# Last group's experts served last, and the tokens' final rows finished in tiles beside the last rounds

## The chip, the cores and the metric

The kernel runs on one core of a Trainium2 chip. The metric is the device time of the whole launch in microseconds (us). Engines are called by the names of the profile: PE (matrix products), DVE and ACT (elementwise work), POOL (here small roots and all indirect DMAs), SP (issues the plain DMAs). All data are fp32.

## The reference, cut to what matters

One decoder layer for 1024 prompt tokens and 8 decode tokens, 1032 rows of 1024 values. Attention and a recurrent branch give a residual row `x2` for each token. Then comes a mixture of experts: each token chooses one of 4 groups, and in it 2 of 8 experts; the outputs of the two are weighted and added to the residual, and a last RMSNorm follows:

```python
g_idx = jnp.argmax(lg, axis=-1)                                  # group, 1 of 4
le_sel = jnp.take_along_axis(le, g_idx[:, None, None], axis=1)[:, 0]
top_v, top_i = lax.top_k(softmax(le_sel), TOP_K)                 # 2 of the group's 8 experts
for g in range(N_GROUPS):
    hh = silu(x @ wg[g]) * (x @ wu[g]) * comb[:, g]              # 1024 -> 256, 8 experts
    y = y + hh @ wd[g]                                           # 256 -> 1024
out = rmsnorm(x2 + y, final_g)
```

A token thus uses experts of one group only. With the reference's own inputs the groups are chosen by 274, 263, 253 and 242 tokens. The counts of tokens of the 32 experts run from 41 to 98: experts 0 to 5 have at most 98, the largest of experts 6 to 23 are 81, 74, 74, 70, 70, 68, 68, 67, 67 and the nine others at most 61; experts 24 to 31 have 77, 73, 73, 62, 57, 54, 46, 42.

## The kernel before, in words

Up to about 450 us the kernel computes `x2` and the router. It writes three tables to HBM: `xtab` (the normed rows), `x2d` (the residual rows) and `rowlist`.

**Rounds.** The experts are put in an order `ordt` (by count, the first 6 fixed) and cut into strips of 32 rows: 4 strips for each of the first 6, 3 for the next 12, 2 for the last 14; 88 strips in all, and 4 strips make a round. So there are 22 rounds (`NU`), n = 0 to 21. The first rounds use one expert each, the last ones two. A round is, on PE, `round_gu` (gate and up products), `round_y` (down product) and `unit_hT` (a transpose between them); the order on PE is `round_gu(n+1)`, `round_y(n)`, `unit_hT(n+1)`. DVE runs, for each n in this order, `unit_h(n+1)`, `unit_y(n)` (the second half of the round's output out of PSUM into `yo`), `turn(n+3)` (transpose of gathered rows), and in some n small bookkeeping (`blocks_over`, `levels`, `table`). ACT does the tanh, the first half of the output and the copy of `hT`. POOL gathers a round's rows from `xtab` (`gather`, 4 indirect DMAs, four rounds ahead) and writes the output rows of each round to `ypair` in HBM (`spread_round`, one indirect DMA). `yo` has two buffers; the copy of round n waits until the spread of round n-2 has landed (`yo_out`).

**Weights.** SP loads for each expert 2 MB (`load_gu_at`) and 1 MB (`load_dn_at`), 7 buffers of each; a buffer is loaded again when the last round that reads it is done. SP's loads go in one queue (q1 of the profile), POOL's indirect DMAs in another (q0).

**The end.** When the last spread has landed (`g_free`), SP loads the two output rows of every token from `ypair` in 9 tiles of 128 tokens (1 MB each). For each tile: `add_y` on DVE adds the two weighted rows to one half of `x2`, PE adds them to the other half with diagonal matrices, ACT squares and sums, `total` on DVE, `root` on POOL, `finish` on DVE, and SP writes the tile to `y`. All `x2` rows were loaded before in one DMA of 4 MB. If some expert has more rows than its strips, `vtab` holds a count `nv` over 0 and further rounds run; with these counts `nv` is 0.

## Time and profile before

| | |
|---|---|
| median of 3 runs | 764.11 us (761.32 to 765.03) |
| profiled execution, its own time | 761.19 us |
| its span, first to last instruction | 759.4 us |
| around the span | 1.8 us |
| busy in the span: PE, DVE, ACT, POOL | 93%, 52%, 28%, 26% |
| HBM read, written | 154.27 MB, 25.78 MB |

The span is what the trace shows; the rest of the execution's time lies around it. A line such as L1705 is a line of the kernel, here the copy in `unit_y`. "Idle before" in a row is the time for which the engine stood still before the instruction, with what ended it.

### The profile page before, as it was taken

The page shows a single profiled execution, that of the slowest core. Times are in us where ns is not written, and L with a number is a line of the kernel's source. Part 1 is how long each engine was busy: PE and PEld are TensorE (multiplying, and loading weights), DVE is VectorE, ACT ScalarE, POOL GpSimd, SP SyncE. Part 2 cuts the span into 40 slices and gives each one's busy share as a digit, 9 for nine tenths or more (in the row PEclk, how much of TensorE's full clock was granted, in tenths as well). Part 3 has the DMA queues.
Part 4 walks back from the last instruction along what each step waited for, and adds up shares of the span by engine and source line. Part 5 has one row for each costly group of instructions (what it writes and reads, how often), then busy time and mean ns, then how long its engine had stood idle before and what let it go on. Part 6 is the DMA issues. An engine that isn't in the chain of part 4 may idle for free.

```text
span 759.4 us, 11121 instructions
## 1 busy us (share of the span) xinstructions
PE 705.4 (93%) x4071; PEld 346.7 (46%) x4071; DVE 397.6 (52%) x1107; ACT 213.3 (28%) x502; POOL 195.2 (26%) x208
## 2 busy tenths in 40 slices
PE   9999999999999999899999958999999999968575
PEld 6555555557666655455555542223222322212131
DVE  0777667774667664676565661343332333221358
ACT  3566645611551543311112110110111011100123
POOL 1011111010212423021111233755444544400111
PEclk9999999999999999999999958999999999999878
DMA  8911030040110013985221758899999999999897
GB/s 315 353 41 66 28 127 1 3 171 1 63 63 0 1 55 120 387 288 211 83 84 64 308 190 314 333 366 369 358 382 420 428 423 425 426 424 423 356 382 287
DMA packets 35544, 173.56 MB, mean 229 GB/s; under 512 B 6882, under 2 KB 13486, under 8 KB 25226
## 3 DMA queue, kind: packets, MB, share of 16 engines
q1 hardware_dynamic: 27058, 154.27, 51.6%
q0 software_dynamic: 8000, 17.24, 6.0%
q10 hardware_dynamic: 432, 1.34, 0.4%
q8 instruction: 32, 0.52, 0.3%
q14 instruction: 22, 0.18, 0.1%
HBM read 154.27 MB, written 25.78 MB: 237 GB/s over the span
## 4 chain that ended last, share of the span: by engine, by line
PE 65%; DVE 14%; DMA 9%; ACT 5%; issue 4%; SPq 1%; POOL 1%; DVEq 0%; POOLq 0%; ACTq 0%
PE PS L2190 17%; PE PS L2206 8%; PE PS L2009 6%; PE PS L2001 6%; PE PS L1987 4%; PE PS L1837 4%; DMA BIG<-in_wexp 4%; PE PS L1968 3%; DMA RD<-xtab,rot 2%; PE PS L1838 2%; PE PS L1957 2%; DVE RD L1225 2%; DMA BIG<-ypair 2%; PE PS L1821 2%; PE PS L2049 2%
## 5 line engine op out<-in xcount | busy, mean ns | idle before, releaser
L2190 PE MATMUL PS<-BIG,RD 128*32 128x512 f32 x1184 | 155.6, 619 | 10.7 <-issue 8.0
L881 POOL DMA_INDIRECT RD<-xtab,rot x84 | 85.2, 1014 | 39.1 <-issue 24.7
L2190 PEld LDWEIGHTS PS<-BIG,RD 128*32 128x32 f32 x1184 | 42.6, 114 | 98.7 <-issue 98.7
L2206 PE MATMUL PS<-BIG,RD 128*32 128x512 f32 x616 | 76.0, 592 | 2.2 <-issue 1.3
L1837 PE MATMUL PS<-BIG 128*128 128x512 f32 x128 | 66.1, 598 | 0.0
L1689 DVE SCALAR_TENSOR_TENSOR RD<-RD,PS 128x256 f32<-128x256 f32 x22 | 9.2, 416 | 103.4 <-ACT RD L1145 103.4
L778 POOL TENSOR_TENSOR stat<-stat,mhalf 128x1 f32<-128x1 f32 (+1 forms) x27 | 15.5, 577 | 185.3 <-DVE stat L1215 83.7
L2009 PE MATMUL PS<-BIG 128*128 128x512 f32 x128 | 59.5, 609 | 0.3 <-DVE xin L1488 0.3
L1711 DVE STREAM_TRANSPOSE RD<-RD 128x1024 f32<-128x1024 f32 x21 | 43.3, 2064 | 31.3 <-DMA RD<-xtab,rot 31.3
L2001 PE MATMUL PS<-BIG 128*128 128x512 f32 x128 | 58.2, 598 | 0.0
L1987 PE MATMUL PS<-BIG 128*128 128x344 f32 x192 | 57.3, 454 | 0.0
L900 POOL DMA_INDIRECT ypair<-RD,rot x22 | 23.0, 1044 | 117.0 <-DVE RD L1705 111.4
L1145 ACT ACTIVATE RD<-PS 128x256 f32<-128x256 f32 x22 | 8.5, 385 | 157.3 <-PE PS L2190 150.7
L1987 PEld LDWEIGHTS PS<-BIG 128*128 128x128 f32 x192 | 36.2, 190 | 18.7 <-issue 0.2
L2206 PEld LDWEIGHTS PS<-BIG,RD 128*32 128x32 f32 x616 | 21.8, 110 | 47.1 <-issue 47.1
L1968 PE MATMUL PS<-BIG 128*128 128x344 f32 x144 | 43.3, 452 | 0.0
L1705 DVE COPY RD<-PS 128x512 f32<-128x512 f32 x22 | 15.2, 691 | 48.9 <-PE PS L2206 48.9
L1225 DVE CUSTOM_DVE_ANT_0 RD<-PS,cst,sinkb 128x256 f32<-128x256 f32 x64 | 26.5, 479 | 23.4 <-PE PS L1821 23.4
L1838 PEld LDWEIGHTS PS<-BIG 128*128 128x128 f32 x128 | 24.3, 190 | 30.6 <-issue 30.6
L1838 PE MATMUL PS<-BIG 128*128 128x256 f32 x128 | 38.1, 379 | 0.0
L2009 PEld LDWEIGHTS PS<-BIG 128*128 128x128 f32 x128 | 24.1, 195 | 27.8 <-issue 27.1
L2001 PEld LDWEIGHTS PS<-BIG 128*128 128x128 f32 x128 | 23.6, 190 | 27.2 <-issue 27.0
(323 smaller groups left out, 1070.8 us busy)
## 6 DMA issues: line engine op xcount, KB each, us to landing
BIG<-in_wexp SPq DMA_DIRECT2D x26, 2048.0 KB, 10.0
BIG<-in_wexp SPq DMA_DIRECT2D x30, 1024.0 KB, 16.1
RD<-in_wexp SPq DMA_DIRECT2D x4, 2048.0 KB, 17.7
BIG<-ypair SPq DMA_DIRECT2D x8, 1024.0 KB, 8.8
xin<-in_x SPq DMA_DIRECT2D x13, 512.0 KB, 4.1
BIG<-in_wxy SPq DMA_DIRECT2D x4, 1024.0 KB, 4.8
xin<-in_wexp SPq DMA_DIRECT2D x4, 1024.0 KB, 13.0
BIG<-x2d SPq DMA_DIRECT2D x1, 4096.0 KB
```

Source lines behind the costliest of these rows:

```text
L881: pool.indirect_dma_start(xg[:, p3, j * CHUNK_D:(j + 1) * CHUNK_D], None, xtab.rearrange("t (q e) -> (t q) e", q=NQ), bass.IndirectOffsetO ...
L900: pool.indirect_dma_start(ypair, bass.IndirectOffsetOnAxis(pids_all[:, n:n + 1].bitcast(U32), 0), yo[:, n % 2, :], None, bounds_check=TOPK ...
L1225: V.tensor_tensor_reduce(E[:, q, 256 * i:256 * i + 256], PS[:, SBANK[q], 256 * i:256 * i + 256], mask, 1.0, sinkb[:, h:h + 1], ALU.add, AL ...
L1711: V.transpose(xgT[:, n % 2, :], xg[:, n % 3, :].rearrange("p (j c k) -> p j k c", j=PER_R, k=KD)).then_inc(xgd_ok, 1)
L1837: MM(PS[:, q, :], xk, wqkv[:, k, 0:ATTN], start=(k == 0), stop=(k == KD - 1))
L1838: o = MM(PS[:, kv, 0:2 * KV], xk, wqkv[:, k, ATTN:QKV], start=(k == 0), stop=(k == KD - 1))
L1968: o = MM(PS[:, c, 0:CHUNK], wxy[p][:, k, 0:P], xT_all[:, k, c * CHUNK:(c + 1) * CHUNK], start=(k == 0), stop=(k == KD - 1))
L1987: o = MM(PS[:, 3 + c, 0:CHUNK], wxy[p][:, k, P:2 * P], xT_all[:, k, c * CHUNK:(c + 1) * CHUNK], start=(k == 0), stop=(k == KD - 1))
L2001: MM(PS[:, a_bank(i, n), :], mT_all[:, k, t * P:(t + 1) * P], wout[:, k, 512 * n:512 * n + 512], start=(k == 0), stop=(k == NFT - 1))
L2009: o = MM(PS[:, 2 * n + 1, :], mT_all[:, NFT + k, t * P:(t + 1) * P], wout[:, NFT + k, 512 * n:512 * n + 512], start=(k == 0), stop=(k == N ...
L2190: o = MM(PS[own, 2 + p2, :], xgT[:, p2, at:at + STRIP], wgu[place_of(n, j) % NG][:, k * 512:(k + 1) * 512], start=(k == 0), stop=(k == KD ...
L2206: o = MM(PS[own, 5 + half, :], hT[:, p2, k, own], wdn[place_of(n, j) % ND][:, at:at + 512], start=(k == 0), stop=(k == KF - 1))
```

## The change

**Order of the experts.** The experts of the last group (24 to 31) get a key that puts them last. The strips become 6 x 4, 9 x 3, 9 x 2 (the first three groups, 69 strips) and 3 x 3, 5 x 2 (the last group): 88 strips, 22 rounds as before. From round 18 on only experts of the last group are served; the output rows of all other tokens are complete when the spread of round 17 has landed.

**Tiles by class.** The 790 tokens of the first three groups are put in 7 tiles (0 to 6, the last with 22 rows), the 242 "late" tokens in tiles 7 and 8. A list `clist` in HBM holds token and weights for each place (`classes`, `positions` on DVE, two small products on PE, 9 scatters `class_row` on POOL, loaded back as `cl` by ACT).

**Fetching the tiles.** POOL gathers `x2` rows (`tile_x`, 4 KB a row) and pairs of output rows (`tile_y`, 8 KB a row) into weight buffers that have come free, between the spreads of the last rounds. `ypair` is filled with zeros early, so that late tokens' missing rows read as zero.

**Last two rounds.** Rounds 20 and 21 (`KEPT`) are not written to `ypair`. Their rows stay in `yo`; PE adds them to tiles 7 and 8 with selection matrices `S` (`kept_rows`), and `tile_join` adds the result. From round 19 on ACT copies both halves of `yo`.

**Finishing.** A tile is `tile_add` (DVE, both whole rows), square (ACT), `tile_total` (DVE), `tile_root` (POOL), `tile_finish` (DVE), and `tile_out`, an indirect DMA of POOL to `y`. Tiles 5 and 6 are added up on PE. The old end is kept for `nv` over 0 alone; `flag` sends the kernel there too if the late tokens are more than 256 or the others more than 896.

```diff
-NFIX, NBIG, NSMALL = 6, 12, 14
-CAPS = [4] * NFIX + [3] * NBIG + [2] * NSMALL
+NFIX, NBIG, NSMALL = 6, 9, 9
+NEARLY = NFIX + NBIG + NSMALL
+LBIG = 3
+CAPS = [4] * NFIX + [3] * NBIG + [2] * NSMALL + [3] * LBIG + [2] * (NE - NEARLY - LBIG)
+R_LATE = sum(CAPS[0:NEARLY]) // PER_R
+KEPT = range(NU - 2, NU)
+SERVED = [0, 1, 2, 3, 7, 8, 4, 5, 6]
+ADDED = [0, 1, 2, 3, 4, 7, 8]
+ON_PE = [7, 8, 5, 6]
+WHOLE_PE = [5, 6]
...
+        rest = [wgu[s][:, 3072:4096] for s in (4, 5, 6, 0)]
+        tkx = [wgu[s][:, 2048:3072] for s in (4, 5, 6)] + rest[0:2] + [wgu[s][:, 2048:3072] for s in (0, 1)] + rest[2:4]
+        tky = [wgu[s][:, 0:2048] for s in (4, 5, 6)] + wdn[4:6] + [wgu[s][:, 0:2048] for s in (0, 1)]
+        tky += [wdn[6], xg[:, 1:3, :].rearrange("p a b -> p (a b)")]
...
+            pool.wait_ge(mem0, 8)
+            pool.dma_start(ypair[0:TOPK * SEQ, :].rearrange("(p n) d -> p n d", p=P),
+                           zeros.rearrange("p (o d) -> p o d", o=1).to_broadcast([P, TOPK * NPT, D_MODEL])).then_inc(lists_init, 16)
             pool.memset(sqacc, 0.0).then_inc(pool_done, 1)
...
+            def tile_x(k):
+
+                alone(pool)
+                pool.indirect_dma_start(tkx[k], None, x2d, token_of(k), bounds_check=TOKENS - 1, oob_is_err=False)\
+                    .then_inc(tile_in[min(k, NET)], 16)
+
+            def tile_y(k):
+
+                alone(pool)
+                pool.indirect_dma_start(tky[k], None, ypair.rearrange("(q two) d -> q (two d)", two=2), token_of(k),
+                                        bounds_check=TOKENS - 1, oob_is_err=False).then_inc(tile_in[min(k, NET)], 16)
+
+            def tile_out(k):
+
+                pool.wait_ge(ob_ok, SERVED.index(k) + 1 + OB_OK)
+                alone(pool)
+                pool.indirect_dma_start(a["y"], token_of(k), tkx[k], None,
+                                        bounds_check=TOKENS - 1, oob_is_err=False).then_inc(y_out, 16)
...
-            for n in range(1, NU):
+            for n in range(1, R_LATE + 1):
                 if n + 4 < NU:
                     gather(n + 4)
                 spread_round(n)
+                if 3 <= n < 6:
+                    for t in range(3 * (n - 3), 3 * (n - 2)):
+                        class_row(t)
+                if n == 7:
+                    for i in range(len(KEPT)):
+                        slot_places(i)
+            pool.wait_ge(gu_ps, last_round(25) + 1)
+            tile_x(0)
+            tile_x(3)
+            for p in range(2):
+                pool.wait_ge(yo_out[p], 16 * ((R_LATE + 2 - p) // 2))
+            tile_y(0)
+            pool.wait_ge(gu_ps, last_round(27) + 1)
+            for k in (1, 2):
+                tile_x(k)
+                tile_y(k)
+            spread_round(R_LATE + 1)
+            pool.wait_ge(y_ps, 2 * last_round(25) + 2)
+            tile_y(3)
+            tile_x(4)
+            pool.wait_ge(gu_ps, last_round(29) + 1)
+            for k in (5, 6):
+                tile_x(k)
+                tile_y(k)
+            tile_x(7)
+            tile_x(8)
+            spread_round(R_LATE + 2)
+            pool.wait_ge(y_ps, 2 * last_round(27) + 2)
+            tile_y(4)
+            for p in range(2):
+                pool.wait_ge(yo_out[p], 16 * ((KEPT[0] + 1 - p) // 2))
+            pool.wait_ge(xgd_ok, NU)
+            tile_y(7)
+            tile_y(8)
+            tile_root(0)
+            tile_root(1)
+            tile_out(0)
+            tile_out(1)
+            for i in range(2, NTL):
+                tile_root(SERVED[i])
+                if i >= 3:
+                    tile_out(SERVED[i - 1])
+            tile_out(SERVED[NTL - 1])
...
+            def classes():
+                V.memset(prow, NOQ)
+                V.memset(Lv[:, NT:], 0.0)
+                V.memset(Lp[:, 0:1], 0.0).then_inc(dve_done, dq.up())
+                V.tensor_tensor(Lv[:, 0:NT], gsel[:, :, N_GROUPS - 1], cst[:, K_VALID:K_VALID + NT], ALU.mult).then_inc(dve_done, dq.up())
+                for t in range(NT):
+                    dve.wait_ge(dve_done, dq.now())
+                    o = V.tensor_tensor(Lp[:, t + 1:t + 2], Lp[:, t:t + 1], Lv[:, t:t + 1], ALU.add)
+                    o.then_inc(*((dve_done, dq.up()) if t < NT - 1 else (cls_ok, 1)))
...
             for n in range(NU):
                 if n + 1 < NU:
                     unit_h(unit(n + 1))
-                unit_y(unit(n))
+                if n < R_LATE + 2:
+                    unit_y(unit(n))
                 if n + 3 < NU:
                     turn(n + 3)
+                if n == 0:
+                    classes()
                 if n == 1:
                     blocks_over()
+                    pair_rows((0, 1))
+                if n == 2:
+                    positions()
...
+                if n == R_LATE + 2:
+                    for i, k in enumerate(WHOLE_PE):
+                        for c in range(TOPK):
+                            V.tensor_scalar(dgx[:, i, c, :], ident, cl[:, k, 1 + c:2 + c], None, ALU.mult)
+                    for i in range(len(KEPT)):
+                        places(i)
+                    for k in (0, 1, 2):
+                        tile_add(k)
+            tile_add(3)
+            tile_total(0)
+            tile_total(1)
+            tile_finish(0)
+            tile_add(4)
+            tile_finish(1)
+            tile_total(2)
+            tile_add(7)
+            tile_finish(2)
+            tile_total(3)
+            tile_add(8)
+            tile_finish(3)
+            tile_join(7)
+            tile_join(8)
+            tile_total(7)
+            for i in range(5, NTL):
+                tile_total(SERVED[i])
+                tile_finish(SERVED[i - 1])
+            tile_finish(SERVED[NTL - 1])
...
+                if n == 1:
+                    pe.wait_ge(cls_ok, 1 + CLS_OK)
+                    MM(PS[:, 0, 256:256 + NT + 1], upper, Lv, start=True, stop=False)
+                    MM(PS[:, 0, 256:256 + NT + 1], ones[:, :], Lp, start=False, stop=True).then_inc(cpos_ps, 1)
...
+            for i in range(len(KEPT)):
+                kept_rows(i)
...
     order = NE - 1 - np.arange(NE) + np.maximum(NFIX - np.arange(NE), 0) * (1 << 20)
+    order = order - (np.arange(NE) >= NEARLY) * (1 << 20)
```

## Rows read from the trace of the kernel before

**Rows 1.** Busy time, clock and DMA by stretches of the expert stage and end.

```profile
core 0: us, PE busy (x) PEld busy (x) DVE busy (x) ACT busy (x) POOL busy (x), PEclk, DMA share, GB/s
520.00:540.00 20.00, 20.00 (x190) 6.04 (x182) 7.11 (x12) 2.35 (x5) 8.82 (x9) 1.00 0.97 378
...
660.00:680.00 20.00, 14.06 (x118) 4.17 (x114) 4.29 (x6) 1.74 (x4) 1.59 (x2) 0.91 1.02 430
...
710.00:720.00 10.00, 3.20 (x32) 0.93 (x24) 4.91 (x20) 0.60 (x1) 2.24 (x2) 0.77 0.87 356
720.00:730.00 10.00, 3.69 (x6) 1.69 (x7) 2.82 (x4) 0.00 (x0) 0.10 (x1) 0.54 0.76 302
...
740.00:750.00 10.00, 8.83 (x20) 3.25 (x18) 9.81 (x19) 3.89 (x12) 2.17 (x4) 1.00 0.99 378
```

**Rows 2.** Chain that ended last: start us, us, engine and line.

```profile
487.06 2.10 DVE RD L1711
490.41 7.00 PE PS L2190 x64
497.41 3.43 PE PS L2206 x32
...
681.89 27.59 DMA BIG<-in_wexp
709.56 3.67 PE PS L2206 x32
714.87 6.29 DMA ypair<-RD,rot
```

**Rows 3.** DMA queues, 684 to 685 us: packets, MB, share; issues with us to landing.

```profile
q1 hardware_dynamic: 53, 0.41, 96.7%
...
ypair<-RD,rot POOLq DMA_INDIRECT x1, 8.2
```

**Rows 4.** DMA queues, 688 to 689 us.

```profile
q1 hardware_dynamic: 34, 0.27, 63.8%
q0 software_dynamic: 35, 0.14, 34.8%
```

**Rows 5.** DMA queues, 707 to 708 us.

```profile
q1 hardware_dynamic: 91, 0.43, 102.6%
```

**Rows 6.** Instructions of DVE in time, around 487 us.

```profile
487.06 2.10 DVE L1711 STREAM_TRANSPOSE RD<-RD 128x1024 f32<-128x1024 f32 x1 [7.57 <-DMA RD<-xtab,rot]
489.07 0.39 DVE L1689 SCALAR_TENSOR_TENSOR RD<-RD,PS 128x256 f32<-128x256 f32 x1
```

**Rows 7.** Groups by line and shape: count | busy us, mean ns | idle before.

```profile
L900 POOL DMA_INDIRECT ypair<-RD,rot x22 | 23.0, 1044 | 117.0 <-DVE RD L1705 111.4 <-issue 5.6
...
L1505 DVE SCALAR_TENSOR_TENSOR RD<-xin,stat,RD 128x1024 f32<-128x1024 f32 x5 | 6.4, 1282 | 2.7 <-POOL stat L778 2.7
...
L778 POOL TENSOR_TENSOR stat<-stat,mhalf 128x1 f32 x9 | 5.2, 576 | 28.6 <-DVE stat L1789 28.6
...
L1488 DVE SCALAR_TENSOR_TENSOR BIG<-PS,stat,RD 128x512 f32<-128x512 f32 x6 | 4.5, 750 | 0.2
...
L2056 PE MATMUL PS<-RD,cst 128*128 128x32 f32 x18 | 3.3, 266 | 3.0 <-DVE RD L1555 3.0
...
L1565 DVE TENSOR_TENSOR RD<-RD 128x1 f32<-128x1 f32 x9 | 2.5, 283 | 0.3
```

**Rows 8.** Instructions of POOL in time, 60 to 330 us.

```profile
64.97 0.77 POOL L804 DMA_DIRECT2D rowlist<-RD  x1
...
199.71 1.05 POOL L818 TENSOR_SCALAR RD<-RD 128x1032 f32<-128x1032 f32 x1 [37.59 <-ACT RD L1060]
```

**Rows 9.** Instructions of POOL in time, end of the kernel.

```profile
732.28 0.84 POOL L778 TENSOR_TENSOR stat<-stat,mhalf 128x1 f32 x1 [10.91 <-DVE stat L1789]
```

**Rows 10.** Instructions of DVE in time, end of the kernel.

```profile
731.96 0.75 DVE L1773 SCALAR_TENSOR_TENSOR BIG<-BIG,comb 128x512 f32<-128x512 f32 x1
...
756.34 0.73 DVE L1784 SCALAR_TENSOR_TENSOR RD<-BIG,stat,cst 8x512 f32<-8x512 f32 x1
```

More of the change, by code:

```diff
@@ L271, in build @@
         eg = RD.cut(4)
-        ohg = RD.cut(4)
         lem = RD.cut(N_PER_GROUP, N_GROUPS)
@@ L495, in build @@
         X3P_PS = NPT
+        cls_ok = th_ok
+        CLS_OK = NFT
+        cpos_ps = sqrt_ok
+        CPOS_PS = NFT
+        ptab_out = a_ok
+        PTAB_OUT = NFT
+        csc = scat[0]
+        CSC = 160
+        cl_in = out_ok
+        CL_IN = NFT
+        qw_in = scat[1]
+        QW_IN = 128
+        S_ok = es_ok
+        S_OK = NPT
+        X3_GEN = len(ADDED)
+        x3_ok = vd_ok
+        X3_OK = NPT
+        var3_ok = x_var
+        VAR3_OK = NT
+        rs3_ok = x_rstd
+        RS3_OK = NT
+        ob_ok = y2_ok
+        OB_OK = NFT
+        tile_in = [sem("tile_in%d" % i) for i in range(4)] + [scat[0], scat[1], xg_in[1], xg_in[2]]
+        TILE_IN = [0, 0, 0, 0, CSC + 16 * NT, QW_IN + 16 * len(KEPT), 448, 448]
+        y_out = tile_in[0]
+        Y_OUT = 32
         XG0 = PER_R * len(range(0, NU, 3)) - (PER_R - 1)
@@ L776, in _ @@
             pool.memset(blank, NOROW).then_inc(gm0, 1)
+            pool.memset(zeros, 0.0).then_inc(mem0, 1)
             def root(out, var, signal):
@@ L1683, in _, with runs @@
             V.memset(jnk32, 0.0).then_inc(cnt_ok, 1)
+            def runs(j):
+                left = list(range(R_BIG, NU))
+                col = {n: NE * strip(n, j)[1] + strip(n, j)[0] for n in left}
+                while left:
+                    n = left[0]
+                    best = [n]
+                    for d in (1, 2, 3):
+                        if n + d in left:
+                            own, step = [n, n + d], col[n + d] - col[n]
+                            while own[-1] + d in left and col[own[-1] + d] - col[own[-1]] == step:
+                                own.append(own[-1] + d)
+                            if step > 0 and len(own) > len(best):
+                                best = own
+                    left = [m for m in left if m not in best]
+                    d = best[1] - n if len(best) > 1 else 1
+                    step = col[best[1]] - col[n] if len(best) > 1 else 1
+                    yield slice(n, best[-1] + 1, d), slice(col[n], col[best[-1]] + 1, step)
@@ L1797, in _, with add_y @@
[L1797 to L1808 removed]
+                def add_y(t):
+                    dve.wait_ge(yp_in[t], 16 + YP_IN[t])
+                    x2 = x2_all[:, t, HALF:]
+                    V.scalar_tensor_tensor(x2, yp[t][:, HALF:D_MODEL], comb[:, t, 0:1], x2, ALU.mult, ALU.add).then_inc(dve_done, dq.up())
+                    dve.wait_ge(dve_done, dq.now())
+                    V.scalar_tensor_tensor(x2, yp[t][:, D_MODEL + HALF:], comb[:, t, 1:2], x2, ALU.mult, ALU.add).then_inc(x3_ok, 1)
@@ new lines, in total @@
+                def total(t):
+                    dve.wait_ge(ss3_ok, 2 * t + 3 + NTL)
+                    V.scalar_tensor_tensor(ss3[:, t:t + 1], ss3[:, t:t + 1], D_MODEL * EPS, ss3b[:, t:t + 1], ALU.add, ALU.add)\
+                        .then_inc(var3_ok, 1)
+                dve.wait_ge(g_free, 2)
+                for t in range(NT):
+                    for k in range(TOPK):
+                        o = V.tensor_scalar(dgc[:, t, k, :], ident, comb[:, t, k:k + 1], None, ALU.mult)
+                o.then_inc(diag_ok, 1)
@@ L1811, in _ @@
+                dve.wait_ge(x2_in, 32 + X2_IN)
+                add_y(0)
+                add_y(1)
+                total(0)
+                for t in range(NT):
+                    if t + 2 < NT:
+                        add_y(t + 2)
+                    if t + 1 < NT:
+                        total(t + 1)
+                    finish(t)
+                dve.wait_ge(vtab_ok, 1)
         @block.tensor
@@ L2241, in unit_y, with kept_rows @@
                     o.then_inc(y_ps, 1)
+            def kept_rows(i):
+                n = KEPT[i]
+                pe.wait_ge(yoa_ok, n + 2)
+                pe.wait_ge(yod_ok, n + 2)
+                for j in range(NLT):
+                    for half in range(2):
+                        o = MM(PS[:, t_banks[NET + j][half], :], S[i][:, j * P:(j + 1) * P], yo[:, n % 2, 512 * half:512 * half + 512],
+                               start=(i == 0), stop=(i == len(KEPT) - 1))
+                    if i == len(KEPT) - 1:
+                        o.then_inc(x3p_ps, 1)
             pe.wait_ge(xg_in[0], 16)
```

351 lines of the change are left out of this document (247 added, 104 removed).

## The prediction

> **What bounds the kernel now.** I read the page first (its DMA line and the PE line of the 40 slices), then the stretches of the expert stage, the chain that ended last, the DMA queues in stretches of 1 us, and DVE and POOL in order of time. The reader is to see three phases. Until about 550 us PE is the bound: a round is 7.0 us of gate and up products and 3.4 us of down products [rows 2], with some 0.4 us of transposes 10.8 us, and PE is busy in all 20 us of a 20 us stretch while the DMAs move 378 GB/s [rows 1]. Late rounds use up to two experts each, 6 MB in 10.8 us, more than the queues deliver, so later, as from 660 us, PE stands still at times (14.06 busy of 20) at 430 GB/s [rows 1]; the last weights land at 681.9 + 27.6 = 709.5 us and round 21 can do its down product only then [rows 2]. The third phase, 709.5 to 759.4, is the end proper: 3.7 us of PE, the last copies, 6.3 us until the last spread has landed [rows 2], then the load of the pairs of rows, a stretch at 302 GB/s with PE and DVE nearly idle, then tiles at the pace of DVE, 9.81 busy of 10 us, and of DMA, 378 GB/s [rows 1]. Unused DMA capacity after 709.5 is what the change can win: against 430 GB/s, 1.7 us in 710 to 720, 3.0 in 720 to 730, 1.2 in 740 to 750 and what follows the last load.
>
> **The change part by part.** Each term is in the profiled execution's time.
>
> *Zeros in `ypair`, lists, semaphores.* 8.4 MB of zeros are written from about 161 us. POOL then has nothing to do for 37.6 us [rows 8]. A POOL DMA of 128 pieces takes 0.77 us to issue [rows 8]; 2048 pieces cost between that and 16 x 0.77 = 12.3 us, the transfer 8.4 MB at 430 GB/s, 20 us. Both end inside the 37.6 us: nothing; without that cover up to 20. The copies into `pids_all` leave a place where DVE waits for a gather anyway and go to rounds 1 and 3: 25 copies, 12 and 13 at a time, of about 0.2 us each, after a `turn`, when DVE has some 4 us before the next `unit_h`. Nothing too, and nothing gained. In rounds 3 to 5 POOL issues 3 more DMAs of 1.04 + 0.3 us beside its five [rows 7], 10.7 of 10.8 us: just hidden.
>
> *Round 0.* `classes` is not hidden. The chain runs from the gather's landing (7.6 us of idle DVE) through the transpose of 487.06 us, and `unit_h(2)` stands right behind that transpose on DVE, at 489.07; PE waits for it until 490.4 [rows 2, 6]. In the change 13 DVE instructions come between, 9 of them each waiting for the one before. By the similar one-column addition, 0.28 us each, at most 3.5 [rows 7]; with 0.1 us each, 1.3. I take 2.6. PE does two more small products in round 1, each two passes of 0.27 us [rows 7] with their weight loads: 0.9. PE has no slack there and a weight buffer is released only by a finished round, so the whole phase moves by 3.5 us (bounds 1.3 to 4.9). At the DMA bound that is 3.5 x 378/430 = 3.1 us [rows 1].
>
> *Order of experts and strips.* The same 32 x 3 MB of gate, up and down blocks come in the same number of rounds. Experts 16 to 24 of the order are wanted up to a round earlier, so PE waits more in rounds 15 to 18, but rounds 20 and 21 need what they needed. Nothing at 709.5.
>
> *Fetching tiles.* Before, 12.7 MB of `x2` and pairs went after the last weights. Now POOL's queue holds them beside the weights. Alone, queue q1 sends 53 packets in 1 us; with a spread active 34 go from q1 and 35 from q0, and the sum stays 410 GB/s or so [rows 3, 4]. Thus a tile DMA does not use idle capacity: it takes every second packet from the weights. In front of `spread_round(19)` stand all of `x2` (1032 rows of 4 KB, 4.2 MB) and the pairs of tiles 0, 1, 2, 3, 5, 6 (662 rows of 8 KB, 5.4 MB): 9.65 MB, at 430 GB/s 22.4 us. The page "DMA: Bandwidth & Descriptors" of the Trainium skill, section "Queues, rings and completion order", states that each engine alternates between its queues packet by packet; the row's 34 to 35 agrees, and it is the rule that speaks against this change. Without the change the data had left the queue some 3 us before 709.5: at 707 us the packets are already 4.7 KB on average, those of the `x2` rows, no longer 8 KB [rows 5]. So spread 19 lands at 709.5 - 3.0 + 22.4 + 3.1 = 732.0 us, with or without the weights behind it, since bytes decide (bounds: 0 to -4 for the 3.0; 22 to 24 for the 22.4).
>
> A spread issued into the backlog lands after 8.2 us, one of 384 KB [rows 3]. The Trainium skill's page "DMA: Bandwidth & Descriptors", section "Anatomy of one DMA — SWDGE (gpsimd) path", gives 2 us and the bytes at 436 GB/s; that would be 2.9 us here, and by it the spread would land some 5 us earlier, the sum 5 us shorter. The trace contradicts it under load, and I do not use it.
>
> *What waits for spread 19.* POOL waits for it before `tile_y(7)`, and behind that wait stand in POOL's order `tile_y(8)`, all `tile_root` and all `tile_out`. DVE's `tile_finish(0)` waits for the root, and behind it stand all other adds, joins and finishes of DVE. So although tiles 0 to 3 have been fetched, no tile is finished before POOL is free: 732.0 + 2 x 1.35 for the two issues + 0.6 for the root [rows 7] = 735.3 us.
>
> *DVE from there.* 7 finishes of a whole tile at 1.28 (9.0), tiles 5 and 6 from PSUM at 4 x 0.75 (3.0), `tile_add` of 4, 7, 8 at 2 x 1.28 each (7.7), joins 4 x 0.75 (3.0), 7 totals at 0.15 (1.1) [rows 7]: 23.8 us. Before, DVE added only half a row (1.5 us a tile), since PE had the other half; now both halves of seven tiles are DVE's. After `tile_join(8)` the order is a chain of square, total, root, finish over three engines; I add 3.5 us for its handoffs (bounds 0 to 7). A root of 0.58 took 0.84 us when it fell on an addition of DVE with two inputs in SBUF [rows 7, 9, 10], so 0.3 a time is in that. The page "GPSIMD Engine Reference" of the Trainium skill, section "Key points", says that POOL shares its SBUF interfaces with such DVE instructions. That agrees; if each of the last five roots waited out a whole 1.28 us, 5 us more would follow. PE's `kept_rows`, 8 products, end before DVE comes to the joins: hidden. Last finish: 735.3 + 23.8 + 3.5 = 762.6.
>
> *The last write.* 0.3 + 1.04 us to issue on POOL, and landing: before, from the end of DVE's last instruction (757.1) to 759.4, 2.3 us, with a plain DMA [rows 10]. 3.6, bounds 2.3 to 6. End: **766.2 us**, against 759.4: +6.8.
>
> The profiled execution took 761.19 us with its span of 759.4, and its median stands at 764.11, 2.9 higher. I add 6.8 to each: 768.0 for a profiled execution of this kind, **771 us** for the median. The bounds together: -2 to +19, so 762 to 783 for this case; with less extreme mixes 763 to 781.
>
> **Rivals.**
> (a) *The tile reads cost nothing beside the weights* (faster). If both queues together moved more than one, the weights would still land at 709.5 and spread 19 about 716. POOL free at 719, DVE's 27.3 us and 3.6: 750, with the 3.1 us of round 0 753; median 755 to 758. For it: the stretch of 720 to 730 at 302 GB/s shows time to win. Against: 0.41 MB in 1 us with both queues active (0.27 + 0.14), 0.41 MB with one [rows 3, 4]. It decides from about 500 GB/s on in 670 to 720 us. 0.13.
> (b) *The costs cancel* (no change). The terms are right, but DVE absorbs `classes`, and the handoffs hide: 766.2 - 3.1 - 3.5 = 759.6, median 761 to 767. 0.27.
> (c) *The spreads hold up the last rounds* (slower still). The copy of round 20 waits for spread 18, which stands behind the `x` and `y` of tiles 1 and 2 in q0, 3 MB at half rate, 14 us. If it lands after the weights, `unit_hT(21)` and round 21's products come after 732, `kept_rows` after 740 and the joins wait: +5, 776 in the median. For it: one queue, strictly in order. Against: by my count spread 18 lands near 719, before the last weights at about 724. 0.15.
> (d) *The change doesn't do it*: `flag` or an overfull expert sends the kernel to the old end. The inputs' counts (242 late, 790 others; largest experts 81 and 77 of 96, tenth 61 and fourth 62 of 64) exclude it; it would cost the whole old end, over 50 us. 0.01.
>
> **How the numbers follow.** The forecast itself has 0.44. A measurement of this kernel tells changes from 0.5%, 3.8 us. Faster: most of (a), 0.13. Within: (b) and the low edge of the forecast, 0.29. Slower: the rest, 0.58. The 8-in-10 range takes in (b), the upper part of (a) and (c): 757 to 780.
>
> **What the profile would show.** `unit_h(2)` near 491.7 rather than 489.1. The last weights near 724 at an unchanged 420 to 430 GB/s, PE more idle from 660 to 725 than before. POOL's wait ahead of `tile_y(7)` ended by a spread near 732; the first `tile_finish` at about 736 and then DVE busy over 85%. Tile 6 last, out near 766. The prediction is wrong if the first finish comes before 725 (queues, the spread's place), if the last weights land before 715 (sharing), or if DVE needs less than 22 or more than 32 us from the first finish to the last.

## The result

| | this kernel | before, same chip |
|---|---|---|
| median | 776.31 us (774.73 to 777.3, 4 runs) | 762.72 us (757.14 to 765.03, 4 runs) |
| ratio | 1.0194, 95% interval 1.0163 to 1.0225 | |
| span of the profiled execution | 775.5 us | 759.4 us |

The change makes the kernel 1.9% slower: 13.6 us in the medians, 16.1 in the two profiled spans. The forecast was 771.0 in 757 to 780, with 0.58 on slower. The direction and the mechanism held; the sum was 9.3 us short in the spans and 5.3 in the medians.

The stretches of the expert stage and of the end first. Columns: stretch, length, then busy time of PE, PEld, DVE, ACT, POOL with their instructions, the granted clock, the DMA share and GB/s.

```profile
480.00:500.00 20.00, 17.89 (x151) 5.60 (x154) 9.48 (x39) 1.75 (x4) 15.43 (x16) 0.91 0.94 365
500.00:520.00 20.00, 20.00 (x186) 6.05 (x182) 9.35 (x32) 2.73 (x6) 7.34 (x8) 1.00 0.86 320
...
660.00:680.00 20.00, 18.20 (x160) 5.54 (x156) 6.18 (x6) 2.35 (x5) 6.95 (x7) 0.96 1.01 426
680.00:700.00 20.00, 12.25 (x94) 3.30 (x90) 3.53 (x4) 1.37 (x3) 7.19 (x8) 0.74 1.01 422
...
730.00:740.00 10.00, 9.59 (x36) 3.40 (x29) 0.00 (x0) 2.98 (x5) 1.89 (x2) 0.83 0.76 289
740.00:750.00 10.00, 10.00 (x25) 4.49 (x24) 8.09 (x8) 0.29 (x2) 4.41 (x6) 1.00 0.74 290
750.00:760.00 10.00, 2.19 (x6) 0.64 (x4) 8.48 (x13) 4.04 (x9) 5.60 (x5) 0.86 0.17 68
760.00:770.00 10.00, 0.00 (x0) 0.00 (x0) 5.53 (x8) 1.94 (x8) 7.78 (x8) 0.50 0.48 197
```

Beside [rows 1]: with tile reads in the queues the rate in 660 to 700 us is the same 422 to 426 GB/s, and PE is busy for 12.25 of 20 us in 680 to 700 (16.69 before), but for 18.20 in 660 to 680 (14.06 before). In 730 to 740 DVE does nothing at all. What moved by then is told by the DMA totals, here of the kernel before from 480 to 709.5 us (its last weights) and of this one from 480 to 736.96 (its spread 19).

```profile
DMA packets 14246, 92.42 MB, mean 403 GB/s; under 512 B 3243, under 2 KB 3539, under 8 KB 7776
```

```profile
DMA packets 17036, 102.13 MB, mean 397 GB/s; under 512 B 4520, under 2 KB 4816, under 8 KB 9777
```

The chain that ended last, from the last spread on: start, us, what.

```profile
713.62 23.34 DMA ypair<-RD,rot
...
737.80 1.00 POOL BIG L997
738.80 0.31 issue
739.11 1.00 POOL RD L997
740.13 0.59 POOL stat L841
740.75 1.29 DVE BIG L2048
...
769.69 1.08 POOLq L1096
```

This is the forecast's chain link for link: spread 19 is issued at 713.62, lands at 736.96, and only then come the two reads, the root and the first finish. Four instructions of DVE in time:

```profile
490.02 1.72 DVE L1909 TENSOR_TENSOR wr<-wr 128x1 f32<-128x1 f32 x9
491.66 0.41 DVE L1955 SCALAR_TENSOR_TENSOR RD<-RD,PS 128x256 f32<-128x256 f32 x1
...
746.90 1.36 DVE L2020 SCALAR_TENSOR_TENSOR BIG<-BIG,wr 128x1024 f32<-128x1024 f32 x1 [1.09 <-DMA RD<-ypair,wr]
...
768.20 0.74 DVE L2053 SCALAR_TENSOR_TENSOR BIG<-PS,stat,cst 128x512 f32<-128x512 f32 x1
```

The first pair is `classes` and `unit_h(2)` behind it, at 491.66 where it was at 489.07 [rows 6]. The row of 746.90 is the addition of tile 7, which waits for the last rows to be read. In the kernel before the last full tile of pairs landed at 739.19 + 8.16 = 747.4 us, as its chain shows (the 8 rows of the last tile follow, and nothing waits for them):

```profile
739.19 8.16 DMA BIG<-ypair
```

So the reads of the end are over at the same time in both kernels. Before, DVE's last instruction then began at 756.34 [rows 10], here at 768.20: 9.7 us and 22.0 us of work behind the last read. And PE, around the last weights and in round 3:

```profile
492.58 0.44 PE L2578 MATMUL PS<-cst,RD 128*128 128x128 f32 x2 [2.10 <-DVE RD L1958]
...
493.30 8.77 PE L2541 MATMUL PS<-RD 128*32 128x512 f32 x64
...
728.84 5.34 PE L2557 MATMUL PS<-BIG,RD 128*32 128x512 f32 x32 [3.20 <-DMA BIG<-in_wexp]
```

### The profile page after: what moved, and what is told of

Its sections match the earlier page's. It is cut to its first block, busy times and chain, and to the rows that moved or that the text cites. A ratio compares the mean times of both kernels' runs of the same rounds, so it can differ in the third digit from the quotient of the medians.

```text
span 775.5 us, 11146 instructions
## 1 busy us (share of the span) xinstructions
PE 704.9 (91%) x4061; PEld 346.7 (45%) x4061; DVE 405.0 (52%) x1131; ACT 213.5 (28%) x491; POOL 238.5 (31%) x247
## 4 chain that ended last, share of the span: by engine, by line
PE 60%; DVE 14%; DMA 10%; issue 7%; ACT 4%; POOL 3%; SPq 1%; POOLq 0%; DVEq 0%; ACTq 0%
PE PS L2541 15%; PE PS L2557 8%; PE PS L2360 6%; PE PS L2352 5%; PE PS L2338 4%; PE PS L2188 4%; DMA BIG<-in_wexp 4%; PE PS L2319 3%; DMA ypair<-RD,rot 3%; DMA RD<-xtab,rot 2%; PE PS L2189 2%; PE PS L2308 2%; DVE RD L1422 2%; PE PS L2172 2%; PE PS L2400 1%
## 5 line engine op out<-in xcount | busy, mean ns | idle before, releaser
L2541 PE MATMUL PS<-BIG,RD 128*32 128x512 f32 x1184 | 153.0, 609 | 3.3 <-DVE RD L1977 2.2
L2557 PE MATMUL PS<-BIG,RD 128*32 128x512 f32 x608 | 83.0, 639 | 21.3 <-issue 18.1
L841 POOL TENSOR_TENSOR stat<-stat,mhalf 128x1 f32<-128x1 f32 x27 | 17.2, 639 | 161.2 <-DVE stat L1412 83.0
L2338 PEld LDWEIGHTS PS<-BIG 128*128 128x128 f32 x192 | 36.2, 190 | 18.7 <-issue 0.2
L2541 PE MATMUL PS<-RD 128*32 128x512 f32 x224 | 44.3, 627 | 0.0
L1971 DVE COPY RD<-PS 128x512 f32<-128x512 f32 x19 | 13.1, 691 | 57.0 <-PE PS L2557 57.0
L969 POOL DMA_INDIRECT ypair<-RD,rot x20 | 20.6, 1028 | 72.7 <-DVE RD L1971 69.0
L2189 PEld LDWEIGHTS PS<-BIG 128*128 128x128 f32 x128 | 24.3, 190 | 30.6 <-issue 30.6
L2360 PEld LDWEIGHTS PS<-BIG 128*128 128x128 f32 x128 | 24.1, 194 | 27.8 <-issue 27.1
## 6 DMA issues: line engine op xcount, KB each, us to landing
ypair<-RD POOLq DMA_DIRECT2D x1, 8192.0 KB, 22.3
xin<-in_wexp SPq DMA_DIRECT2D x4, 1024.0 KB, 14.7
```

Source lines behind the costliest of these rows:

```text
L969: pool.indirect_dma_start(ypair, bass.IndirectOffsetOnAxis(pids_all[:, n:n + 1].bitcast(U32), 0), yo[:, n % 2, :], None, bounds_check=TOPK ...
L2189: o = MM(PS[:, kv, 0:2 * KV], xk, wqkv[:, k, ATTN:QKV], start=(k == 0), stop=(k == KD - 1))
L2338: o = MM(PS[:, 3 + c, 0:CHUNK], wxy[p][:, k, P:2 * P], xT_all[:, k, c * CHUNK:(c + 1) * CHUNK], start=(k == 0), stop=(k == KD - 1))
L2360: o = MM(PS[:, 2 * n + 1, :], mT_all[:, NFT + k, t * P:(t + 1) * P], wout[:, NFT + k, 512 * n:512 * n + 512], start=(k == 0), stop=(k == N ...
L2541: o = MM(PS[own, 2 + p2, :], xgT[:, p2, at:at + STRIP], wgu[place_of(n, j) % NG][:, k * 512:(k + 1) * 512], start=(k == 0), stop=(k == KD ...
L2557: o = MM(PS[own, 5 + half, :], hT[:, p2, k, own], wdn[place_of(n, j) % ND][:, at:at + 512], start=(k == 0), stop=(k == KF - 1))
```

## The experiments

Each is an edit of the changed kernel. All medians are in us; the kernel before stood at 763.07, 763.02, 762.43 and 762.65 in the four groups of runs that were made together (the first four, the next three, the next three, the last two). The groups ran on different chips; where a difference across groups comes out otherwise by the ratios than by the medians, both are given. Only `e1` to `e4` were planned at the start: the other eight follow from what the traces of those before them showed.

**The classes ahead of the turn** (`e1_classes_early`). In DVE's loop:

```diff
+                if n == 0:
+                    classes()
                 if n + 3 < NU:
                     turn(n + 3)
-                if n == 0:
-                    classes()
```

> One edit: classes() stands before turn(3) in round 0, where DVE idles for a gather. Theory (the work behind the transpose delays unit_h(2), PE goes cold, and a shift of PE at 490 us is a shift of every weight buffer's release): unit_h(2) 1.9 us earlier than in the changed kernel, gate products of round 3 back to 7.0 us from 8.7, so PE 3.6 us earlier from 505 us on, and 3 us (0.4%) off the end, 772.5 in the span of 775.5. Rival (the early shift is swallowed, since the DMAs are the bound later): same end within 1 us, last weights still land at 728.8.

Median 773.28 (771.7 to 775.43), ratio 1.0156 (1.0123 to 1.019): 3.0 less than the change. Its rows of DVE and of PE:

```profile
484.66 2.08 DVE L1977 STREAM_TRANSPOSE RD<-RD 128x1024 f32<-128x1024 f32 x1 [5.62 <-DMA RD<-xtab,rot]
486.67 0.38 DVE L1955 SCALAR_TENSOR_TENSOR RD<-RD,PS 128x256 f32<-128x256 f32 x1
```

```profile
488.28 7.07 PE L2541 MATMUL PS<-RD 128*32 128x512 f32 x64
```

`unit_h(2)` follows its transpose at once, the clock stays at its upper level and the products of round 3 take 7.07 us, not 8.77. (All of this lies some 3.3 us earlier than in the change before the edit can act: the products of round 2 began at 476.66, in the change at 479.97. So the two spans don't price the edit, and I go by the medians.) The term of round 0 was priced at 3.1 us. Two later pairs of kernels that differ in it show 3.7 (with the tail of `e5`; 2.4 by the ratios) and, together with another edit, 1.5 (2.1 by the ratios).

**Tile reads without bytes** (`e2_no_tile_bytes`). `tile_x` and `tile_y` issue the same DMAs, but only the row of token 0 is fetched; the rest of each tile is left as it lay on chip.

```diff
-  ... token_of(k), bounds_check=TOKENS - 1, ...
+  ... token_of(k), bounds_check=0, ...
```

> Leaves out the fetched rows: tile_x and tile_y are issued and waited for as before, but only token 0's row is in bounds, so hardly a byte moves. Theory (bytes beside the weights decide): 9.65 MB less ahead of spread 19, so the last weights land at 713 instead of 728.8, spread 19 at about 716 instead of 737, first finish at 720, and the end at 720 + 28 for DVE + 6 = 754 to 757. Rival (POOL's issues, the order of the last rounds or PE's clock hold the end): the last weights stay after 722 and the end after 765.

One execution: 759.24, span 757.5, so this figure carries the whole scatter of single executions. The bytes are worth 18.0 us in the spans. The forecast's two terms for them made 22.4 - 3.0 = 19.4. POOL and DVE in that run:

```profile
718.41 1.07 POOL L997 DMA_INDIRECT BIG<-ypair,wr  x1 [1.74 <-issue]
```

```profile
723.08 1.27 DVE L2048 SCALAR_TENSOR_TENSOR BIG<-BIG,stat,cst 128x1024 f32<-128x1024 f32 x1
...
749.81 0.74 DVE L2053 SCALAR_TENSOR_TENSOR BIG<-PS,stat,cst 128x512 f32<-128x512 f32 x1
```

Spread 19, issued at 714.33, when the weights are over, has landed by 718.4 instead of taking 23.3 us, and the first finish comes 17.7 us earlier. But DVE needs 723.08 to 750.55, 27.5 us, from the first finish to the last, as in the change (28.2). So this is also the bound of what the idea can give as it is written: with all tile reads free, 757.5 against 759.4 before.

**The spread ahead of the tiles** (`e3_spread_first`). The spread overtakes 2.8 MB of reads in POOL's queue (392 rows of 4 KB and 150 of 8 KB).

```diff
+            spread_round(R_LATE + 2)
             for k in (5, 6):
                 tile_x(k)
                 tile_y(k)
             tile_x(7)
             tile_x(8)
-            spread_round(R_LATE + 2)
```

> One edit: spread 19 stands ahead of the six tile DMAs of tiles 5 to 8 in POOL's queue. Theory (a landing in a strictly ordered queue is late by the bytes ahead of it): spread 19 lands about 727 instead of 737, tile_y(7) is issued at 728 instead of 737.8, the DMA gap of 730 to 741 us closes; the first finish is at about 731, but DVE then waits for tile 4 to land near 738 to 740, so the end gains only 4 to 6 us (0.6%). Rival (POOL being held is the whole loss): the end gains the full 10 us. Rival 2 (DVE's chain is all): no gain.

Median 774.55 (774.29 to 776.11), ratio 1.0163 (1.0136 to 1.0189): 1.8 less, not 4 to 6. The spread does land 6.9 us earlier (POOL goes on at 730.86, was 737.80) and the first finish is 6.9 us earlier too. Then:

```profile
733.81 1.28 DVE L2048 SCALAR_TENSOR_TENSOR BIG<-BIG,stat,cst 128x1024 f32<-128x1024 f32 x1 [3.38 <-POOL stat L841]
740.43 1.28 DVE L2020 SCALAR_TENSOR_TENSOR BIG<-xin,wr,BIG 128x1024 f32<-128x1024 f32 x1 [5.33 <-DMA xin<-ypair,wr]
...
745.30 1.28 DVE L2020 SCALAR_TENSOR_TENSOR BIG<-BIG,wr 128x1024 f32<-128x1024 f32 x1 [1.01 <-DMA RD<-ypair,wr]
```

DVE has one finish to do and stands still again, now for the rows of tile 4. Their read is issued behind the spread in both kernels, and the reads of tiles 5 to 8 that the spread has overtaken now stand between the two. The last rows (DVE's wait ahead of tile 7 is for those of tiles 7 and 8 together) land at 745.3 instead of 746.9. The bytes are the same, and behind the last of them the same work is left.

**Two roots ahead of the wait** (`e4_roots_first`).

```diff
+            tile_root(0)
+            tile_root(1)
             for p in range(2):
                 pool.wait_ge(yo_out[p], 16 * ((KEPT[0] + 1 - p) // 2))
             pool.wait_ge(xgd_ok, NU)
             tile_y(7)
             tile_y(8)
-            tile_root(0)
-            tile_root(1)
```

> One edit: the roots of tiles 0 and 1 stand ahead of POOL's wait for spread 19. Theory: the first finish is at about 730 instead of 740.75, but tile_add(4) behind it on DVE waits for its rows until about 740, so only the 1.3 us of the first finish and little more is gained: the end 1 to 2 us earlier, within 0.3%. Rival (the held root is what makes the end late): 5 us or more.

Median 776.97 (775.81 to 778.08), ratio 1.02 (1.0169 to 1.0232): nothing gained. Here the order of DVE is the reason:

```profile
727.05 1.27 DVE L2048 SCALAR_TENSOR_TENSOR BIG<-BIG,stat,cst 128x1024 f32<-128x1024 f32 x1
737.56 1.28 DVE L2020 SCALAR_TENSOR_TENSOR BIG<-xin,wr,BIG 128x1024 f32<-128x1024 f32 x1 [9.23 <-DMA xin<-ypair,wr]
```

Tile 0 is finished 13.7 us earlier, and next in DVE's order is the addition of tile 4, whose rows are not there. The idle time has only moved.

**Another order of the tail** (`e5_tail_order`, `e6_tail_and_classes`). With the spread ahead:

```diff
-SERVED = [0, 1, 2, 3, 7, 8, 4, 5, 6]
+SERVED = [0, 1, 2, 3, 5, 6, 4, 7, 8]
 # PE: tiles 5 and 6 ahead of kept_rows
 # ACT: square(0) to square(3) in round 20, ahead of round 21's copies
 # DVE: add 3, total 0, 1, finish 0, 1, total 2, 3, finish 2, 3,
 #      total 5, 6, finish 5, 6, add 4, add 7, total 4, join 7, add 8,
 #      total 7, join 8, finish 4, total 8, finish 7, 8
 # POOL: root 0, 1 ahead of the wait for spread 19 (as in e4), the rest to match
```

> The run with spread 19 ahead, and besides the order of the tail changed: tiles 0 to 3 are finished while the rest is fetched, PE does the whole tiles 5 and 6 before the kept rows, and they are finished before tile 4; tiles 4, 7 and 8, the last to be fetched, come last. Nothing is fetched later or earlier and no instruction is added. In the run with only the spread ahead the last reads landed at 745.3 us and 23.0 us of DVE, roots and writes stood behind them, because four finishes, the joins and the finishes of tiles 4, 5, 6, 7, 8 were still to do. Theory 1 (the bytes set when the last read lands, and what decides is how much work stands behind it): the last reads land at 745 again, behind them only adds of 7 and 8, joins, three finishes: last finish near 757, span near 764, median about 765. Rival (the tail is a chain of handoffs of some 28 us from POOL's release on, in whatever order; as with no tile bytes, where it was 27.5 us): first finish at 734 plus 28 plus 6, span 768 or more and median above 769.

> The run before and the classes of round 0 set ahead of the turn of round 3. If the two gains add (3 us in the median for the classes alone), median 762 and span 761: no longer told from the kernel before. If the classes' gain was only one of clock, it is within 1 us of the run before.

`e5`: median 773.09 (768.99 to 774.97), ratio 1.0122 (1.0071 to 1.0173), span 773.2. By the number the rival's. Its reason was another than the rival's, though:

```profile
742.20 0.18 DVE L2047 SCALAR_TENSOR_TENSOR stat<-stat 128x1 f32<-128x1 f32 x1 [2.59 <-ACT junk L1352]
747.35 0.16 DVE L2047 SCALAR_TENSOR_TENSOR stat<-stat 128x1 f32<-128x1 f32 x1 [4.97 <-ACT junk L1352]
...
764.63 1.28 DVE L2057 SCALAR_TENSOR_TENSOR BIG<-BIG,stat,cst 128x1024 f32<-128x1024 f32 x1 [1.54 <-POOL stat L841]
```

I had left out what PE needs for a whole tile, 5.2 us. Tiles 5 and 6 are squared at 742 and 747, and DVE waited there with tile 4, already landed, next in line. `e6`: median 769.37 (766.13 to 770.51), ratio 1.0091 (1.0059 to 1.0123): 3.7 less in the medians, 2.4 by the ratios, whose intervals overlap. That is in line with a gain of the classes that adds, but does not prove it; the 762 that I expected stood on an `e5` of 765.

**DVE kept full** (`e9_dve_full`). PE has its old order again, and DVE:

```diff
-SERVED = [0, 1, 2, 3, 7, 8, 4, 5, 6]
+SERVED = [0, 1, 2, 3, 4, 5, 7, 6, 8]
 # DVE: add 3, total 0, 1, finish 0, 1, total 2, 3, finish 2, 3, add 4,
 #      total 4, finish 4, add 7, total 5, join 7, finish 5, add 8,
 #      total 7, join 8, total 6, finish 7, total 8, finish 6, 8
 # POOL: all roots behind the wait for spread 19 again, order to match
```

> The run with another order of the tail again, since that one left DVE idle for 2.6 and 5.0 us waiting for PE's tiles 5 and 6 while tiles 4, 7 and 8 had landed. Here PE has its old order (kept rows, then tiles 5 and 6), tiles 0 to 3 are finished while the rest is fetched, then 4, 5, 7, 6, 8. Theory 1 (the last read near 745, some 15 us of DVE behind it without a gap, if the order lets it): last finish near 760, span near 767, median near 768, 5 less than the last order. Rival (bound by handoffs): as the last order, span 773.

Median 766.91 (765.58 to 772.98, 9 runs), ratio 1.0067 (1.0041 to 1.0094): 6.2 less than `e5` (4.2 by the ratios, whose intervals overlap) and 7.6 less than `e3` (7.3 by the ratios, intervals apart). From `e3` it differs by the order of DVE's and POOL's instructions alone (and ACT's squares), from `e5` by PE's too. Theory 1 held. Its trace shows which gaps were left:

```profile
741.03 2.48 DVE L2057 SCALAR_TENSOR_TENSOR BIG<-BIG,stat,cst 128x1024 f32<-128x1024 f32 x2 [2.19 <-POOL stat L841]
...
747.30 0.15 DVE L2050 TENSOR_SCALAR stat<-stat 128x1 f32<-128x1 f32 x1 [1.27 <-ACT junk L1347]
748.14 1.28 DVE L2057 SCALAR_TENSOR_TENSOR BIG<-BIG,stat,cst 128x1024 f32<-128x1024 f32 x1 [0.69 <-POOL stat L841]
```

**The last write** (`e7_last_write_plain`, `e8_wait_behind_branch`, `e11_wait_on_sp`). From the end of DVE's last finish to the end of the span are 6.6 us in the change, 2.3 before. Three edits, each alone:

```diff
 # e7: the tile served last, written plainly to a scratch tensor
-            tile_out(SERVED[NTL - 1])
+            sp.wait_ge(ob_ok, NTL + OB_OK)
+            sp.dma_start(x2d[0:P, :], tkx[SERVED[NTL - 1]]).then_inc(smo_out, 16)
 # e8: POOL waits for the writes behind its branch
-            pool.wait_ge(y_out, 16 * NTL + Y_OUT)
             with pool.If(nv > 0):
+                pool.wait_ge(y_out, 16 * NTL + Y_OUT)
                 ...
+            pool.wait_ge(y_out, 16 * NTL + Y_OUT)
 # e11: SP waits for them instead, at its own end
+            sp.wait_ge(y_out, 16 * NTL + Y_OUT)
```

> The changed kernel, with only the write of the tile served last (6) made a plain DMA on SP, to a scratch tensor instead of scattered rows of the output (those rows of the output are left out). In the changed kernel 6.6 us lie between the end of DVE's last finish and the end of the span, 2.3 before. Theory 1 (a scattered write through POOL costs this: issue after the one before, then its own preparation and landing): 3 to 4 us less, span near 772, median near 773. Rival (what ends last is the write of tile 5, issued 1.6 us earlier and of more rows, or the wait for all nine): less than 1.5 us gained.

> The changed kernel with one line moved: POOL waits for the last writes of the output behind its closing branch and no longer ahead of it. In the changed kernel the last data move before 773.0 and the span ends at 775.5; before, the last data move before 759.4, where the span ends. With a plain last write (the run before) the same 2.5 us or so stayed. Theory 1 (behind the wait POOL still jumps over the part for the general path, and that costs the 2 to 2.5 us, among it the fetch of the code it jumps to): span 773 to 773.5, median 2 to 2.5 us less, near 774. Rival (the 2.5 us are the acknowledgement of a scattered write, which takes as long wherever the wait stands): same as the changed kernel, 776.

> The changed kernel with the wait for the last writes of the output taken from POOL to SP, which has nothing else left. In the changed kernel the last scattered write is issued on POOL at 769.83, its last data move before 773.0, and the span ends at 775.5; moving the wait behind the branch changed nothing of that. Theory 1 (what follows is POOL's own closing work of some 2.5 us, which begins only when POOL's last wait is over; before, POOL was long done and SP ended with the landing): 2 us or more gained, median 774 or less, and in the profile the end of DVE's last finish to the end of the span 4.5 us or less (6.6 in the changed kernel as profiled). Rival (the scattered write's landing itself is reported 2.5 us after its data): no gain, 776, the 6.6 us as they are.

| | median | ratio, interval | span | end of POOL's last issue to end of span |
|---|---|---|---|---|
| the change | 776.31 | 1.0194 (1.0163 to 1.0225) | 775.5 | 4.7 |
| `e7` | 777.27 | 1.0219 (1.0165 to 1.0274) | 773.0 | 6.8 |
| `e8` | 775.06 | 1.0171 (1.0135 to 1.0208) | 778.1 | 5.0 |
| `e11` | 775.55 | 1.0164 (1.0128 to 1.0201) | 769.2 | 3.4 |

The last issues, of `e8` and of `e11`, and the plain write of `e7`:

```profile
772.13 0.96 POOL L1004 DMA_INDIRECT out_y<-BIG,wr  x1 [0.54 <-issue]
```

```profile
764.88 0.96 POOL L1005 DMA_INDIRECT out_y<-BIG,wr  x1 [0.54 <-issue]
```

```profile
765.93 0.33 SPq L788 DMA_DIRECT2D x2d<-BIG  x1
```

No median moved by more than it scatters. In `e7` the plain write is issued at DVE's last end and has landed 4.8 us later, at 770.7, beside the writes in front of it; the span ends at 773.0, so the kind of the last write is not the cost. `e8` speaks against the branch: 5.0 us lie behind its last issue, where 2 us less were expected. `e11` has 1.3 us less behind the last issue, and the last kernel below shows 3.5 there. The profiled execution of `e11` was also the fastest of six (spans 769.2 to 775.3); 4.9 of the 6.3 us between its span and the change's were there before the products of round 2 began (475.09, in the change 479.97). Of the 3.0 us by which I had the last write too short, 0.6 is the wait for the issue in front (tile 5's ends at 769.29) and 1.3, in spans, POOL's waiting in place of SP's; what POOL does in them no trace shows. 1.1 stay open.

**All of it** (`e10_all_four`, `e12_all_fuller`). `e10` is `e9` with the edits of `e1` and `e8`. `e12` is `e9` with those of `e1` and `e11`, and DVE's order without the gaps seen in `e9` (POOL's roots to match):

```diff
 # DVE: add 3, total 0, 1, 2, 3, finish 0, 1, 2, 3, add 4, add 7,
 #      total 4, 5, join 7, finish 4, 5, add 8, total 7, join 8,
 #      total 6, finish 7, total 8, finish 6, 8
```

> The run before with the classes ahead of the turn and the wait behind the branch. If the gains add (3 to 4.4 us and 2 us), span 761, median 762: no longer told from the kernel before, 763. If the classes' gain does not carry, median 766.

> The run with all four parts, with this wait in place of the other and two gaps of DVE taken out: the totals of tiles 2 and 3 before the first finish (their roots cost a gap of 2.1 us) and tile 7 added ahead of tile 4's total (gaps of 1.3 and 0.7 us). If the end is DVE's work behind the last read: 3 us less than the 765.4 of that run, and 2 more if the wait moves the end, so 760 to 762. If the last reads bind again (add of tile 7 waiting), 764.

`e10`: median 765.39 (760.03 to 769.81, 12 runs), ratio 1.004 (1.0013 to 1.0068); expected 762. Of the 4.9 us expected 1.5 came (2.1 by the ratios). `e12`: median 762.94 (758.71 to 767.96, 12 runs), ratio 1.0003 (0.997 to 1.0036), span 762.2: 13.4 us less than the change (14.6 by the ratios), level with the kernel before. In its trace the last reads bind again, the case for which 764 was expected:

```profile
736.91 1.28 DVE L2030 SCALAR_TENSOR_TENSOR BIG<-xin,wr,BIG 128x1024 f32<-128x1024 f32 x1 [1.93 <-DMA xin<-ypair,wr]
...
741.77 1.28 DVE L2030 SCALAR_TENSOR_TENSOR BIG<-BIG,wr 128x1024 f32<-128x1024 f32 x1 [2.26 <-DMA RD<-ypair,wr]
...
755.21 1.28 DVE L2058 SCALAR_TENSOR_TENSOR BIG<-BIG,stat,cst 128x1024 f32<-128x1024 f32 x1
```

From 741.77 to its end at 756.49 DVE stands still for some 0.4 us in all, so this order has nothing left to give behind the last read. No version that reads its tiles was faster than the kernel before.

## Why the prediction was right in kind and short in size

| step, in spans | forecast | measured | off |
|---|---|---|---|
| spread 19 lands | 732.0 | 736.96 | +5.0 |
| from there to the first finish | 3.3 | 3.8 | +0.5 |
| first finish to the last one's end | 27.3 | 28.2 | +0.9 |
| to the end of the span | 3.6 | 6.6 | +3.0 |
| end | 766.2 | 775.5 | +9.3 |

*Zeros and lists.* Right: the zeros went out in 22.3 us inside POOL's idle time, and the three more DMAs a round are hidden (the gate products of rounds 4 and 5 lie 10.80 us apart in both kernels).

*Round 0.* Right in place; the size came out near by luck. `unit_h(2)` came at 491.66 (forecast 491.7), 2.6 us later than before as priced, but 0.6 of that was there already (the transpose in front began at 487.70, before at 487.06); `classes` itself cost 1.95, its nine dependent additions 1.72. The two products put the gate products off by 0.35 us, forecast 0.9. What I did not have: PE stood still for 2.10 us (0.43 before), and its products of round 3 then took 8.77 us instead of 7.07. The granted clock over them, in stretches of 2 us (last columns: clock, DMA share, GB/s):

```profile
492.00:494.00 2.00, 1.42 (x14) 0.98 (x18) 1.09 (x3) 0.38 (x1) 1.70 (x2) 1.00 0.96 406
494.00:496.00 2.00, 2.00 (x16) 0.55 (x12) 1.22 (x1) 0.00 (x0) 1.39 (x3) 0.60 0.97 402
496.00:498.00 2.00, 2.00 (x12) 0.42 (x8) 1.83 (x11) 0.00 (x0) 1.70 (x2) 0.55 0.96 373
498.00:500.00 2.00, 2.00 (x24) 0.65 (x20) 0.92 (x12) 0.00 (x0) 1.39 (x3) 1.00 0.58 195
```

Between 494 and 498 it is mostly the lower of its two levels, 1.2 GHz of 2.4; in `e1`, where PE stood still for 0.39 us, it stays at the upper one. But such a pause does not always bring the fall. In `e3`, with `classes` where the change has it:

```profile
494.63 0.44 PE L2578 MATMUL PS<-cst,RD 128*128 128x128 f32 x2 [2.50 <-DVE RD L1958]
...
495.35 7.07 PE L2541 MATMUL PS<-RD 128*32 128x512 f32 x64
```

In the nine profiled executions with this place of `classes` PE stood still for 1.95 to 2.50 us; in six the products of round 3 took 8.38 to 9.78 us, in three (`e3`, `e5`, `e7`) 7.07. With the classes ahead (`e1`, `e6`, `e10`, `e12`) the pause is 0.39 to 0.59 us and they always took 7.07. What decides between the two after the longer pause stays open.

Round 4 started 4.7 us later than before, but 0.9 of that was there when the products of round 2 began (479.97, before 479.03). So 3.7 us, forecast 3.5: 1.7 of pause, 0.35 of products and 1.7 of clock in place of 2.6 and 0.9. In bytes: 345 GB/s in 480 to 560 us against 364 (361 in `e1`), 1.5 MB fewer, 3.6 us at 425 GB/s, where the sum had 3.1. `e1` gives back 3.0 in the median.

*The tiles' bytes.* The step that set the result, and right as a mechanism: 422 to 426 GB/s in the late stage whatever stands in the queues, weights late, and `e2` shows 18.0 us for the bytes. As a term it was mis-sized. Between 480 us and the landing 9.71 MB more were moved than by 709.5 in the kernel before, not 8.4 (9.65 less the 1.3 of the term -3.0): 22.8 us at 425 GB/s, not 19.4. With the 3.6 of round 0 that is 26.4 of the 27.5 us between 709.5 and 736.96. The other 1.1 lie at the end: from 728.84, when the weights are over, to 736.96 the queue moved 2.97 MB, 366 GB/s, and at 425 that is 7.0 us of the 8.1. The weights followed: 728.84 where I had named 724 as the sign. The bytes of the queues tell most of the 1.3 MB too. Pairs of tile 4, issued behind spread 19, had in part moved before it had landed: after 736.96 POOL's queue moved 6.44 MB, where the pairs of tiles 4, 7 and 8 and all output rows make 7.26, so 0.8 MB. 0.4 MB more of the weights fell behind 480 us. The term of -3.0 itself was near: after 709.5 SP's queue of the kernel before moved 15.73 MB, where `x2`, pairs and output rows make 16.91, so 1.2 MB of `x2` had moved, not 1.3.

One reading in the prediction was wrong without touching the sum: the 8.2 us of [rows 3] are not a landing from a backlog in POOL's queue. That spread, issued at 683.38, had weights beside it in the other queue, but POOL had issued nothing for 17.3 us before it. No term uses the figure either; the landing of spread 19 is reckoned by bytes, so a shorter landing time would not have made the sum 5 us shorter.

*What waits for spread 19.* Right, row by row. `e3` shortens this wait and `e4` takes the roots out of it; they gain 1.8 us and nothing, so it is not what costs: DVE's next tile had not been read either. It does hold up the last reads: between 736.96 and 746.9 only 2.72 MB moved, 273 GB/s, since POOL's queue ran dry before `tile_y(7)` was issued. In `e12`, with spread 19 ahead, it is 406 GB/s from that issue to the last landing, which comes at 741.8.

*DVE from there.* Right within 0.9 us, but by two misses that offset: DVE worked 22.1 us of the 28.2 (forecast 23.8) and stood still for 6.1, of which 1.1 for the last reads and 5.0 in handoffs (forecast 3.5). So it was busy for 78%, where the sign said over 85%. What I did not draw from it: which of those 28 us stand behind the last read is a matter of order alone. In the change 22.0 us of work follow the last read, in the kernel before 9.7, in `e12` 14.7. `e9` and `e12` show it: the same reads and the same work, and 7.6 and 11.6 us less than `e3` (`e12` with the classes ahead, worth 1.5 to 3.7 of it).

*The last write.* Failed as a size: 3.6 within bounds of 2.3 to 6, measured 6.6. Its parts, as far as they were found, are told above.

*Rivals.* (a), reads that cost nothing, was made by `e2`: 757.5, where I had worked out 753; PE's last down products at 720.5, not the queues, bind then. It also shows, by this one execution, that (a), had it held, would have ended 0.25% below the kernel before in spans, and not clearly faster. (b) fell with its terms. (c): the copy of round 21 did wait 8.2 us for spread 19, on ACT, but tiles 5 and 6 were done on PE at 752 and DVE came to them at 765.7, so it cost nothing. (d) did not occur.

*Signs.* Besides the 85% one more failed: PE was to be more idle from 660 to 725 than before, and was busy for 50.7 us of the 65, before for 43.0. In the kernel before PE has little left after 713 us; here the late rounds move into that stretch.

## What to carry to other kernels

In a stage where the queues are already full, moving a read forward moves other transfers back by its bytes; ask when the last byte lands, which the move itself hardly changes, and then count the work that stands behind it: here the reads were over at 747 us in both kernels, with 9.7 us of work behind them in one and 22.0 in the other. When something is served in another order than it arrives, write down for each step of the slowest engine when its data land, its partners on the other engines included, and take the steps in that order; that alone was worth 7.6 us here, while removing single waits was worth 0 to 1.8. Work put into a chain of handoffs can cost more than its own length if the engine behind it falls idle, here 1.7 us more by the clock in the profiled execution. And before two traces are compared at a late time, see how far apart they are before the edit can act.
